# An eleventh ring slot for expert weights, and GpSimd's weight sums moved behind the modulation products in the first head

**Profile.** How to read it: one execution, slowest core, us unless ns; L and a number is a source line. 1 busy time by engine, 2 the same in 40 slices (tenths; PEclk the granted TensorE clock), 3 DMA queues, 4 the chain that set the end, 5 groups by cost and what they waited for, 6 DMA issues and landing times.

```text
span 956.3 us, 13194 instructions
## 1 busy us (share of the span) xinstructions
PE 814.2 (85%) x4816; PEld 542.5 (57%) x4816; DVE 420.1 (44%) x971; ACT 271.4 (28%) x548; POOL 137.1 (14%) x159
## 2 busy tenths in 40 slices
PE   6999999999999999999999857563965537799796
PEld 4697889888988898888856313120221201343432
DVE  3599798769776977681137410401000010000102
ACT  6354545454545454440015101010010100110202
POOL 1463152315231613110000000000000000000000
PEclk9999999999999999999999988787977877999999
DMA  9947272637263725479977999999999999999996
GB/s 369 326 109 220 78 230 68 206 92 221 76 195 101 219 77 177 113 272 310 387 301 291 419 428 427 428 428 427 428 427 426 428 427 428 427 429 427 428 423 252
DMA packets 128686, 285.60 MB, mean 299 GB/s; under 512 B 6944, under 2 KB 101376, under 8 KB 115072
## 3 DMA queue, kind: packets, MB, share of 16 engines
q1 hardware_dynamic: 127552, 283.56, 78.4%
q10 hardware_dynamic: 1088, 1.43, 0.5%
HBM read 283.91 MB, written 1.06 MB: 298 GB/s over the span
## 4 chain that ended last, share of the span: by engine, by line
PE 58%; DMA 32%; DVE 5%; SPq 3%; issue 1%; ACT 0%; DVEq 0%; ACTq 0%
DMA arena<-in_w 30%; PE bank L742 18%; PE bank L819 10%; PE bank L1156 8%; PE bank L891 4%; PE bank L1167 3%; PE bank L1065 3%; PE bank L1031 3%; DMA arena<-in_w_mod 3%; SPq L592 2%; PE bank L853 1%; DVE arena L1690 1%; PE bank L833 1%; PE bank L834 1%; PE bank L863 1%
## 5 line engine op out<-in xcount | busy, mean ns | idle before, releaser
L1156 PE MATMUL bank<-arena 128*32 128x512 f32 (+1 forms) x1024 | 144.7, 669 | 80.9 <-DMA arena<-in_w 80.8
L742 PE MATMUL bank<-arena 128*128 128x256 f32 (+1 forms) x896 | 204.7, 379 | 0.3 <-DVE arena L1642 0.3
L742 PEld LDWEIGHTS bank<-arena 128*128 128x128 f32 x896 | 167.2, 189 | 24.5 <-issue 1.2
L1156 PEld LDWEIGHTS bank<-arena 128*32 128x32 f32 (+1 forms) x1024 | 38.9, 125 | 184.5 <-issue 98.3
L2047 DVE TENSOR_TENSOR arena<-arena,bank 128x512 f32<-128x512 f32 x9 | 9.3, 1034 | 235.4 <-PE bank L1156 235.4
L1167 PE MATMUL bank<-arena 128*32 128x512 f32 (+1 forms) x512 | 74.6, 683 | 33.5 <-DMA arena<-in_w 33.5
L819 PE MATMUL bank<-arena 128*128 128x256 f32 x448 | 100.6, 379 | 0.0
L819 PEld LDWEIGHTS bank<-arena 128*128 128x128 f32 x448 | 84.5, 189 | 12.3
L729 POOL TENSOR_TENSOR arena<-arena,rstd 128x512 f32<-128x512 f32 x1 | 1.0, 1039 | 528.3 <-DVE rstd L2189 528.3
L2056 DVE TENSOR_TENSOR arena<-bank,arena 128x512 f32<-128x512 f32 x18 | 12.5, 692 | 129.3 <-PE bank L1167 129.3
L1167 PEld LDWEIGHTS bank<-arena 128*32 128x32 f32 (+1 forms) x512 | 19.3, 127 | 81.9 <-issue 48.7
(11 more groups left out here) (343 smaller groups left out, 1097.0 us busy)
## 6 DMA issues: line engine op xcount, KB each, us to landing
arena<-in_w SPq DMA_DIRECT2D x89, 2048.0 KB, 29.0
arena<-in_w_in SPq DMA_DIRECT2D x72, 512.0 KB, 5.0
arena<-in_w_mod SPq DMA_DIRECT2D x8, 2048.0 KB, 10.9
arena<-in_w SPq DMA_DIRECT2D x10, 1024.0 KB, 15.2
arena<-in_w_mod SPq DMA_DIRECT2D x2, 3072.0 KB, 17.2
arena<-in_w_proj_a SPq DMA_DIRECT2D x8, 512.0 KB, 6.2
arena<-in_w_proj_b SPq DMA_DIRECT2D x8, 512.0 KB, 7.3
arena<-in_w_out SPq DMA_DIRECT2D x2, 2048.0 KB, 15.0
```

Source lines behind the costliest of these rows:

```text
L742: i = mm(dst, w(k), rhs(k), start=k == 0, stop=k == KT - 1)
L1156: i = mm(acc[w * b:w * b + w, :], xg[:, k, w * b:w * b + w], wtile(kind, b, u)[:, k, :], start=k == 0, stop=k == KT - 1)
```

**Starting point.**

- median of 3 runs: 958.01 us (957.98 to 959.43)
- profiled execution: own time, span: 958.34 us, 956.3 us
- busy: TensorE, VectorE, ScalarE, GpSimd: 814.2, 420.1, 271.4, 137.1 us
- chain that ended last: TensorE, DMA, VectorE: 58%, 32%, 5%
- DMA moved: 285.60 MB, mean 299 GB/s
- one load of an expert matrix: 2048.0 KB, median 29.0 us from issue to landing
- modulation products, line 1690: 56, mean 875 ns

**Task.**

```python
mx = jnp.split((sc @ w_mod[l] + b_mod[l])[:, None, :], 6, axis=-1)
mc = jnp.split(scc @ w_mod[l] + b_mod[l], 6, axis=-1)
hx = modulate(rmsnorm(x, norm1_g[l]), mx[0], mx[1])
hc = modulate(rmsnorm(ctx, norm1_g[l]), mc[0], mc[1])
ox, oc = token_mixer(hx, hc, rows, lb_all[l], w_in[l], ...)   # per head: projections, two scans, gates
x = x + mx[2] * ox
hx2 = modulate(rmsnorm(x, norm2_g[l]), mx[3], mx[4])
x = x + mx[5] * hier_moe(hx2, w_rg[l], b_rg[l], w_re[l], b_re[l], w1[l], w3[l], w2[l])

def expert_mlp(t, w1, w3, w2):          # w1, w3: 1024 x 512, w2: 512 x 1024
    return (jax.nn.silu(t @ w1) * (t @ w3)) @ w2

y = jnp.zeros_like(t)
for e in range(N_EXPERTS):              # 32
    y = y + (cw[:, e:e + 1] * expert_mlp(t, w1[e], w3[e], w2[e])).astype(t.dtype)
```

**Change tried.**

1. The framework's scratch area for DMA descriptors is set to 512 bytes in place of its default, and the two small tiles `modA` and `spt` (112 floats a partition) move into the arena. The room goes to a new slot `A_NEW` of 4096 floats, which becomes the first of the ring. Its load (`fetch(0)`) is issued at the start of the last head, once that head's second loads are issued. The other slots follow in the same order as before, each behind the same event, with the number of its load one higher.
2. In the first head alone, GpSimd's sums of the next head's weights wait for `modr_out` (the last modulation product of the head) where they waited for `lv_out` (the step ahead of the products).

```diff
@@ -80,8 +80,9 @@
 TU = T + 2
 A_MG = A_HT + KT * (EDGE + 2 * T)
 A_T = A_MG + 2048
-ARENA = A_T + 11784 + 10
-RING = tuple(SLOT * i for i in (3, 2, 4, 5, 0, 1, 6, 7)) + (A_T, A_HT)
+A_NEW = A_T + 11784 + 10
+ARENA = A_NEW + SLOT
+RING = (A_NEW,) + tuple(SLOT * i for i in (3, 2, 4, 5, 0, 1, 6, 7)) + (A_T, A_HT)
 
 
 def build(nc, x, c, ctx_in, c_ctx, w_mod, b_mod, norm1_g, w_in, conv_w, conv_b, lru_wa, lru_ba, lru_wx, lru_bx,
@@ -132,7 +133,7 @@
         prows = at(A_T + 5120, 2, P)
         par = sb("par", NV, HEADS)
         par2 = sb("par2", 64)
-        modA = sb("modA", 16, 2)
+        modA = at(A_T + 11098, 16, 2)
         modB = sb("modB", 32)
         aff1 = sb("aff1", 2, KT)
         aff2 = modB[:, 16:24]
@@ -142,7 +143,7 @@
         etot = sb("etot", 2, NCH)
         w_rt = sb("w_rt", KT, NG + NE)
         b_rt = sb("b_rt", NG + NE)
-        spt = sb("spt", 5, 16)
+        spt = at(A_T + 11098 + 32, 5, 16)
         ids_i = sb("ids_i", COLS, dt=i32)
         n_i = sb("n_i", 1, dt=i32)
         eps_t = sb("eps_t", 1)
@@ -210,7 +211,7 @@
         o += 3 * 512
         v16, v165 = (at(o + T * i, T) for i in range(2))
         o += 2 * T
-        assert o <= A_T + 11264
+        assert o <= A_T + 11098
         o = A_R
         gg, kk, lf = ([at(o + 512 * (2 * j + d), 2 * T) for d in range(2)] for j in range(3))
         o += 6 * 512
@@ -489,14 +490,14 @@
 
                 at_u, k, b = LOADS[n]
                 c0, wide = UNITS[at_u]
-                if n in (4, 5):
-                    sp.wait_ge(S("proj_mm1"), n - 1)
-                if n == 7:
+                if n in (5, 6):
+                    sp.wait_ge(S("proj_mm1"), n - 2)
+                if n == 8:
                     for b_ in range(2):
                         sp.wait_ge(S(f"merged_out{b_}"), KT // 2)
-                if n == 8:
+                if n == 9:
                     sp.wait_ge(S("wo_mm"), 3)
-                if n == 9:
+                if n == 10:
                     sp.wait_ge(S("rt_mm"), 3)
                     sp.wait_ge(S("xn_out"), 2)
                 if k == "w1" and b == 0:
@@ -535,6 +536,7 @@
                 sp.dma_start(wp[m % 4][1], wpb_v[:, :, P * m:P * m + P]).then_inc(S(f"wp_in{m % 4}"), 16)
 
             second_loads(HEADS - 1)
+            fetch(0)
             sp.wait_ge(S("fb_out"), this(HEADS - 1))
             proj_loads(0)
             sp.wait_ge(S("ix_mm"), this(HEADS - 1, 1))
@@ -542,9 +544,9 @@
             gate_load(HEADS - 1)
             sp.wait_ge(S("og_mm"), this(HEADS - 1))
             proj_loads(2)
-            fetch(0)
+            fetch(1)
             sp.wait_ge(S("mod_mm"), this(HEADS - 1))
-            fetch(1)
+            fetch(2)
             sp.wait_ge(S("gb_mm"), this(HEADS - 1))
             proj_loads(3)
             sp.wait_ge(S("yb_out"), this(HEADS - 1))
@@ -555,12 +557,12 @@
                 sp.dma_start(wo[i], wo_v[:, :, F * i:F * i + F]).then_inc(S("wo_in"), 16)
             proj_loads(6)
             proj_loads(7)
-            fetch(2)
             fetch(3)
+            fetch(4)
             for t in range(2):
                 sp.dma_start(xr[:, t, :], x_cm[32 * t:32 * t + 32]).then_inc(S("xr_in"), 16)
 
-            for n in range(4, len(RING) - 1):
+            for n in range(5, len(RING) - 1):
                 fetch(n)
             fetch_spare()
             fetch(len(RING) - 1)
@@ -672,7 +674,7 @@
                 pool.tensor_tensor(vs4, v12, vs2, ALU.subtract).then_inc(S("v_w"), 1)
                 pool.tensor_tensor(vs3, v11, v21, ALU.subtract).then_inc(S("v_w"), 1)
 
-            def head(h, more, pair=None):
+            def head(h, more, pair=None, sums_behind=("lv_out", 1)):
 
                 def gates(d):
 
@@ -703,7 +705,8 @@
                 prods(0)
                 prods(1)
                 if more:
-                    pool.wait_ge(S("lv_out"), this(h, 1))
+                    name, *d = sums_behind
+                    pool.wait_ge(S(name), this(h, *d))
                     weight_sums(h + 1)
                 inputs(0)
                 inputs(1)
@@ -714,7 +717,7 @@
             pool.tensor_tensor(ht3, c_hi, c_lo, ALU.subtract).then_inc(S("tok_copy"), 1)
             pool.wait_ge(S("hx_out"), KT + 2)
             pool.tensor_tensor(ht4, x_hi, ht2, ALU.subtract).then_inc(S("tok_copy"), 1)
-            head(0, True, 0)
+            head(0, True, 0, ("modr_out",))
             head(1, True)
             with pool.Fori(2, HEADS - 3, 2) as h:
                 value_sums(h)
@@ -2212,7 +2215,7 @@
     import concourse.bacc as bacc
     from concourse.bass_utils import run_bass_kernel_spmd
 
-    nc = bacc.Bacc("TRN2", target_bir_lowering=False, num_devices=1)
+    nc = bacc.Bacc("TRN2", target_bir_lowering=False, num_devices=1, dynamic_dma_scratch_size=512)
     arrays, args = {}, []
     for name in _INS:
         a = np.ascontiguousarray(inputs[name])
```

**Outcome.** Run time went down by 0.85%.

The kernel after takes 950.56 us (950.31 to 950.73), beside 958.72 us (957.98 to 959.57) for the kernel before on the same chip: ratio 0.9915, 95% interval 0.9902 to 0.9928. That is 8.2 us less by the medians, and 7.8 us less by the spans of the two profiled executions (956.3 and 948.5 us).

A forecast was written before the change was run, and what follows sets the result against it. The prediction took weight transfers to bound the end and TensorE to fill the heads behind the first; 4.9 + 2.2 = 7.1 us, from 958.0 to 950.9 us. It forecast 951.0 us, within 949.3 to 953.8 us.

The forecast's parts named there:

- first term of the forecast's sum: Transfer-bound stretch to the last expert load: one 2.10 MB matrix fetched earlier, at 428 GB/s, saves 4.9 us.
- second term, for the first head: End of first head: without GpSimd's sums beside the modulation products, it ends at 86.3 us against 88.52, saving 2.2 us.
- only bytes still to be moved count: From the last projections to the last expert load, weight transfers set the end; the queue moves 428 GB/s without a gap.
- The rival, that this load would hold up the projections' weights by 4.9 us: Last head: added matrix delays projections, full stretch keeps its length, 960.7 us with the first head's 2.2; slower overall: 0.03.
- The heads' gain arrives at the end undiminished: Heads behind the first are filled by TensorE, so its 2.2 us carries through and slots open as much earlier.
- Moving the tiles and shrinking the scratch area costs nothing measurable: Small tiles moved into the arena: the forecast saw no cost.
- forecast sum of 7.1: Whole kernel: 4.9 us for the slot plus 2.2 us for the first head, 958.0 to 950.9 us.

**Why the prediction came true, and where its sum was off.**

The kernel got faster, 958.72 to 950.56 us, for two separate causes that add up. The greater one is that 2.10 MB of expert weights are now fetched in the last head, where the DMA engines have room, in place of the later stretch where they are full: this shortens the full stretch by 5.1 us. The smaller one is that VectorE's modulation products in the first head are no longer slowed by GpSimd's sums, and TensorE no longer waits for them: every later head starts 2.6 us earlier. The time and the first term of the forecast's sum held; the second term, for the first head, was 0.4 us too small and was added up along a path that does not set the pace.

**The 4.9 us for the slot held.** The forecast divided one matrix, 2.10 MB, by the 428 GB/s of the full stretch. Measured from the issue of the loads behind the first expert unit to the landing of the last load, the stretch lasted 411.3 us before and 406.2 us after. It was 406.3 us with only the slot added, 411.1 us with only GpSimd's sums moved, and 411.2 us with the room made and not used. The slot alone gave a ratio of 0.9947 (0.9930 to 0.9964), 5.0 us by the medians.

**It is the early load and not the deeper ring.** The forecast said that only bytes still to be moved count. With the same eleven slots but the new one first filled when the experts had begun, the kernel took 955.42 us, the time with only the sums moved (955.67 us), and the full stretch was 411.2 us. The slot's 2 MB of additional outstanding loads give nothing by themselves: with ten slots the DMA engines already move 428 GB/s at a busy share of 1.01 from 600 to 800 us. The two stretches of the last head show where the load went, in the busy time by stretch of the kernel before and, 2.7 us earlier on its clock, of the kernel after:

```profile
377.00:397.00 20.00, 20.00 (x94) 17.41 (x93) 13.91 (x28) 6.04 (x14) 1.10 (x2) 1.00 0.44 139
```

```profile
374.30:394.30 20.00, 20.00 (x94) 17.40 (x93) 13.90 (x28) 6.05 (x14) 1.09 (x2) 1.00 0.71 243
```

TensorE, VectorE, ScalarE and GpSimd do the same work in the same busy time, and the DMA engines move 243 GB/s where they moved 139: (243 - 139) x 20 us = 2.08 MB, the added matrix.

**The rival, that this load would hold up the projections' weights by 4.9 us, did not happen.** In the kernel after the added load is issued at 382.39 us and the first projection weights at 397.00 us, in the timeline of SyncE's queue:

```profile
382.39 0.58 SPq L509 DMA_DIRECT2D arena<-in_w  x1
...
397.00 0.37 SPq L535 DMA_DIRECT2D arena<-in_w_proj_a  x1
```

The added load landed 9.1 us after its issue, some 5 us before the projection weights were asked for. Those were asked for at 399.71 us before, so they moved by the 2.7 us of the heads and no more. TensorE stays 20.00 of 20 us busy in the stretch shown above.

**The 2.2 us for the first head was too small: it is 2.6 us, and the path behind it was wrong.** The forecast went along VectorE. It let the five modulation products end 4.4 us after their start, by the kernel's mean of 875 ns for each, and added 9.8 us from the step behind them to the start of the next head, read from the second head. Undisturbed, the five products take 3.89 us from first start to last end; the mean was too high since it had slow ones in it. The 9.8 us came out as 10.0 (75.90 to 85.89 us). But neither sets the pace here. In the kernel after, the chain of waits runs over TensorE alone from the products' time to the start of the second head, and from 70 to 89 us TensorE is never idle. Its rows for the sums of the products and for the two steps that matter next:

```profile
77.79 0.36 PE bank L776 x8
...
80.27 0.43 PE bank L882 x2
80.70 2.16 PE bank L745 x10
```

The same three in the kernel before:

```profile
79.58 0.43 PE bank L773 x8
...
82.64 0.70 PE bank L879 x2
83.34 2.16 PE bank L742 x10
```

The first comes 1.8 us earlier, the second 2.4 us and the third 2.6 us, as the start of the second head does (85.89 where it was 88.52). So the 2.6 us are what TensorE lost before: 1.8 us waiting for the products, and most of the rest at the second of these steps, which waited 0.50 us for VectorE (L1866) and took 0.27 us longer. By these rows the length of a product does not matter once the sums are away: the products end at 75.98 us, and even at the forecast's 76.5 us they would be done before TensorE asks for them at 77.79 us. The second head was a poor pattern, because there VectorE does set the pace: the chain of waits of the kernel before runs over it from 127.23 to 132.67 us. That the forecast came within 0.4 us of this term is in part luck. With only the sums moved, the products took the same 3.89 us and the kernel 955.67 us (ratio 0.9967, 0.9955 to 0.9978).

How the sums slow the products is seen in the kernel before, where they run side by side. The view of line 1690 there gives the durations of its five products, in ns, as least, median and greatest:

```profile
L1690 DVE SCALAR_TENSOR_TENSOR arena<-arena x5: 739/1641/1642, 72.1 to 77.9; 128x512 f32<-128x512 f32 x5
```

and its timeline the first two sums beside them:

```profile
72.25 1.71 POOL L658 TENSOR_TENSOR arena<-arena 128x512 f32<-128x512 f32 x1 [0.84 <-DVE arena L1801]
...
74.03 1.60 POOL L660 TENSOR_TENSOR arena<-arena 128x512 f32<-128x512 f32 x1
```

The first product began before a sum and took 739 ns; the later ones began while a sum ran and took 1.64 us. In the kernel after, all five take 739 to 753 ns. The second product ran from 72.87 us to 74.52 us and ended 0.56 us after the first sum; the second sum ended 1.11 us after that product. The sums were slowed as well, 1.60 to 1.71 us in place of 1.27. The Trainium skill, page "SBUF — State Buffer", section "Who interferes with whom", states that a VectorE instruction with two SBUF inputs contends with a GpSimd instruction that reads SBUF, and that the one that issues later waits for the other. The trace agrees with the contention, since the products read two operands from the arena. With the waiting it agrees for the most part: product and sum take turns, but each ends about 0.2 us sooner behind the other (0.56 and 1.11 us) than it takes alone (0.75 and 1.27 us), so they overlap by that much.

**The heads' gain arrives at the end undiminished.** The forecast let it pass through a stretch limited by the queue, because the slots of the ring open as much earlier. With only the sums moved the second head started 2.4 us earlier, the full stretch 2.4 us earlier, and the last load landed 2.6 us earlier.

**Moving the tiles and shrinking the scratch area costs nothing measurable.** Alone they gave a ratio of 0.9996 (0.9987 to 1.0006) and a full stretch of 411.2 us. So nothing shows them as a cost or as the source of the 0.7 us by which the spans' difference of 7.8 us exceeds the forecast sum of 7.1. By the traces that excess is 0.5 us in the start of the full stretch, which came 2.7 us earlier, and 0.2 us in its length. The medians differ by 8.2 us; the remaining 0.4 us is inside the interval of the ratio, which runs from 6.9 to 9.4 us.

**What to carry to other kernels.**

Where a late stage is bound by the bytes it streams and an earlier stage leaves the queue idle, room for one more buffer is worth about its bytes divided by the full rate (4.9 us forecast, 5.1 us measured), provided it is filled in the idle stage; the same buffer filled late was worth nothing measurable here. When pricing the removal of a disturbance, first ask which engine will set the pace behind it, and count what that engine waits for; a like stretch elsewhere in the program is a pattern only if the same engine sets the pace there. Take the duration of undisturbed work from an instance that ran undisturbed, not from the mean over all. A gain early in the program survives a later queue-bound stage if the queue's own start hangs on the work that became earlier.

**What was not expected of the hardware.**

GpSimd's sums and VectorE's products together cost less than one after the other: five products and four sums took from 72.09 to 79.52 us side by side, 7.4 us, while apart they need 3.89 + 5.39 = 9.3 us (72.09 to 75.98 us, and 76.06 to 81.45 us). Running them side by side was the shorter way for the pair, and the slower one for the kernel, since in this stretch TensorE waited for the products and for none of the sums.
